# SiLU of the conditioning input placed after the fifth x block's squares on ScalarE

**Profile.** The page is one execution under the profiler, slowest core; times in us unless marked ns, Lnnn a source line. Parts: engine busy times, 40 slices in busy tenths (PEclk is TensorE's granted clock), DMA queues, the critical chain, the costliest instruction groups (busy, mean ns, idle before and its releaser), DMA issues.

```text
span 595.2 us, 9604 instructions; the slowest of 8 cores (586.7 to 595.2 us)
## 1 busy us (share of the span) xinstructions
PE 571.2 (96%) x3861; PEld 465.4 (78%) x3861; DVE 300.9 (51%) x658; ACT 171.1 (29%) x422; POOL 52.9 (9%) x89
## 2 busy tenths in 40 slices
PE   3698999999999999999999999999999999999998
PEld 1233445555455677799999999999999999999998
DVE  0284159343444698889777756612244388310000
ACT  0353456423323422233333210002533332320000
POOL 1453221122332000000000000000000000000000
PEclk9899999999999999999999999999999999999999
DMA  8948999459643964779999999996998749998000
GB/s 240 338 147 278 306 306 336 181 165 335 248 151 140 307 250 159 266 244 319 339 346 344 346 324 338 334 363 211 312 348 317 274 185 317 327 348 309 11 11 11
DMA packets 31852, 155.20 MB, mean 261 GB/s; under 512 B 6512, under 2 KB 11264, under 8 KB 14656
## 3 DMA queue, kind: packets, MB, share of 16 engines
q1 hardware_dynamic: 30960, 154.19, 76.7%
q10 hardware_dynamic: 848, 0.40, 0.3%
HBM read 153.73 MB, written 0.85 MB: 260 GB/s over the span
## 4 chain that ended last, share of the span: by engine, by line
PE 84%; DMA 6%; DVE 4%; ACT 3%; issue 1%; POOL 1%; SPq 0%; ACTq 0%; DVEq 0%
PE psum L1437 51%; PE psum L1306 7%; PE psum L1410 5%; PE psum L1210 5%; DMA w_in<-in_w_in 3%; PE psum L1173 2%; DMA norm_g<-in_norm_g 2%; PE psum L1366 2%; DMA cacheT<-in_cacheT 1%; DVE row_junk L821 1%; PE psum L1393 1%; PE psum L1321 1%; PE psum L1377 1%; PE psum L1218 1%; PE psum L1250 1%
## 5 line engine op out<-in xcount | busy, mean ns | idle before, releaser
L821 DVE CUSTOM_DVE_ANT_0 row_junk<-ring,c_rows,ada_b 128x1024 bf16<-128x1024 f32 x64 | 80.4, 1280 | 0.1
L957 DVE SCALAR_TENSOR_TENSOR x<-psum,mod,x 128x128 f32<-128x128 f32 x64 | 15.7, 288 | 102.6 <-PE psum L1437 102.6
L650 ACT ACTIVATE relu<-scaled 128x128 f32<-128x128 f32 (+1 forms) x128 | 38.2, 347 | 86.7 <-DVE scaled L982 86.7
L1437 PE MATMUL psum<-hT,ring 128*128 128x146 f32 x416 | 54.6, 288 | 0.1
L982 DVE TENSOR_TENSOR scaled<-psum,rs_own 128x146 f32<-128x146 f32 x80 | 24.8, 309 | 58.3 <-PE psum L1437 57.8
L1437 PEld LDWEIGHTS psum<-hT,ring 128*128 128x128 f32 x416 | 52.7, 189 | 0.4 <-ACT hT L634 0.3
L1437 PE MATMUL psum<-hid,ring 128*128 128x144 f32 x384 | 48.0, 286 | 0.0
L1437 PEld LDWEIGHTS psum<-hid,ring 128*128 128x128 f32 x384 | 47.4, 190 | 0.0
L1306 PE MATMUL psum<-w_uk,cacheT 128*128 128x512 f32 x64 | 33.3, 668 | 14.3 <-DMA cacheT<-in_cacheT 9.2
L1210 PE MATMUL psum<-w_in,xall 128*128 128x320 f32 (+1 forms) x144 | 41.2, 437 | 2.0 <-DMA w_in<-in_w_in 2.0
L1210 PEld LDWEIGHTS psum<-w_in,xall 128*128 128x128 f32 (+1 forms) x144 | 25.0, 179 | 17.4 <-issue 8.3
(11 more groups left out here) (246 smaller groups left out, 981.5 us busy)
## 6 DMA issues: line engine op xcount, KB each, us to landing
ring<-in_pieces SPq DMA_DIRECT2D x52, 1024.0 KB, 13.8
ring<-in_ada_rows SPq DMA_DIRECT2D x16, 1024.0 KB, 7.3
wide_cache<-in_pieces SPq DMA_DIRECT2D x6, 1024.0 KB, 14.7
wide_keys<-in_pieces SPq DMA_DIRECT2D x6, 1024.0 KB, 15.6
wide_cqT<-in_pieces SPq DMA_DIRECT2D x6, 1024.0 KB, 15.7
wide_ckv_tok<-in_pieces SPq DMA_DIRECT2D x6, 1024.0 KB, 17.1
wide_junk<-in_pieces SPq DMA_DIRECT2D x6, 1024.0 KB, 18.0
wide_ckvT<-in_pieces SPq DMA_DIRECT2D x6, 1024.0 KB, 15.7
```

The costliest lines, as they stand in the source:

```text
L650: ins = act.activation(out[:, c0:c1], t[:, c0:c1], func, bias=t[:, OWN + v:OWN + v + 1])
L821: dve.tensor_tensor_reduce(row_junk[:, n % 2, :], homes[HOME[PIECES + i]][:, half * D:(half + 1) * D], c_rows[:, :, v], 1.0, ada_b[:, bloc ...
L957: ins = dve.scalar_tensor_tensor(x[:, m, c0:c1], bank_of(g)[:, c0:c1], per_k(gate, m, v), x[:, m, c0:c1], ALU.mult, ALU.add)
L1437: mm = pe.matmul(bank_of(g, width), w[:, n % 8 * P:(n % 8 + 1) * P], operand[:, k, :], start=k == 0, stop=k == kt - 1)
```

**Starting point.**

| | us |
|---|---|
| median of three runs | 600.49 |
| the profiled execution, time | 597.13 |
| its span, slowest core (core 1) | 595.2 |
| the spans of all cores | 586.7 to 595.2 |
| PE busy | 571.2 (96%) |
| DVE busy | 300.9 (51%) |
| ACT busy | 171.1 (29%) |

**Reference program.**

```python
def ada_modulation(c, w, b):
    m = jax.nn.silu(c) @ w + b
    return jnp.split(m, 6, axis=-1)

def modulated_norm(x, g, shift, scale):
    return rmsnorm(x, g) * (1 + scale[:, None, :]) + shift[:, None, :]

def mla_keys(ckv, w_uk, g_kn):
    return rmsnorm(jnp.einsum('bkl,lhd->bkhd', ckv, w_uk), g_kn)
...
        sh1_p, sc1_p, gt1_p, sh2_p, sc2_p, gt2_p = ada_modulation(c_prompt, ada_w[i], ada_b[i])
...
        h_p = modulated_norm(x_p, norm1_g[i], sh1_p, sc1_p)
...
        x_p = x_p + gt1_p[:, None, :] * m_p
```

**Change tried.** The two SiLU instructions of ScalarE, with the waits for their operands (`c_in`: four small transfers, norm_g the last; `const_set`: the constants), go from ahead of the loop over the x blocks into its sixth pass, ahead of the squares of block 5. Nothing else changes.

```diff
             act.wait_ge(cacheT_0_in[0], 16)
             for dst, src in ((c_cols[:], io["c_cols"]), (ident[:], io["ident"]), (ada_b[:], io["ada_b"]), (norm_g[:], io["norm_g"])):
                 act.dma_start(dst, src).then_inc(c_in, 16)
-            act.wait_ge(c_in, 16 * 4)
-            act.wait_ge(const_set, 1)
-            act.activation(c_silu[:, :, 0:2], c_cols[:], ACT.Silu).then_inc(c_ready, 1)
-            act.activation(c_cols[:], c_cols[:], ACT.Silu).then_inc(c_ready, 1)
             for k in range(KT):
+                if k == 5:
+                    act.wait_ge(c_in, 16 * 4)
+                    act.wait_ge(const_set, 1)
+                    act.activation(c_silu[:, :, 0:2], c_cols[:], ACT.Silu).then_inc(c_ready, 1)
+                    act.activation(c_cols[:], c_cols[:], ACT.Silu).then_inc(c_ready, 1)
 
                 act.wait_ge(x_in[k], 16)
                 if k >= 2:
                     act.wait_ge(xsq_used, k - 1)
                 act.activation(xsq_all[:, k % 2, 0:LATE], xall[:, k, 0:LATE], ACT.Square).then_inc(xsq_ready, 1)
                 if k in KN_AFTER_X:
                     kn_squares(KN_AFTER_X[k])
```

**Effect.** Change in run time: -0.9%.

The changed kernel takes 0.991 of the time of the kernel before (95% interval 0.9883 to 0.9938), so about 5.4 us less: 592.9, 593.26, 593.44 and 594.1 us, a mean of 593.4, against a mean of 598.8 us (596.57 to 600.49).

A forecast was written before the change was run, and what follows sets the result against it. TensorE, busy for 96% of the span, was taken to bound the kernel; closing its 5.03 us gap gains 5.0 us, most of it reaching the end, giving 595 us, between 589.5 and 600, with 0.88 for within 2%.

The forecast's parts named there:

- the 5.0 that were counted: TensorE's standstill after its first two key products: without the gap it goes on at 18.44 us, 5.0 us gained.
- the first key squares start near 14 us: ScalarE, first 40 us: square 0 from 13.1 us, first key squares near 14 us, the second by about 19.5 us.
- The pace of the matmuls behind the gap: TensorE's key products: 24 matmuls in 12.26 us, 4.1 us a product, so the third ends near 22.5 us.
- SiLU behind the fifth block is nearly free: ScalarE: two operations of 0.2 us, perhaps with a table load, where it waits for products anyway; operands landed at 21.66 us.
- w_in and the ring move along with the gain: Ring release moves with the squares, from 32.34 to near 27 us; w_in lands earlier, its 1.98 us wait about unchanged.
- the way to the other side: Bandwidth-bound w_in and ring come no earlier, the 5 us become waiting, late key squares add 2 us: about 602 us.
- Most of the 5 us reaches the end: Stages behind the key products: nothing there is tied to a fixed time, so most of the 5 us shortens the kernel.

**Why the prediction was right in time and direction, and where its steps missed.**

It forecast 595 us and 0.9% less; the ratio is 0.991 (0.9883 to 0.9938), and at full clock the changed kernel took 592.9 to 594.1 us. That the number came so close is in part luck. On the core that was slowest before, the gap was worth 6.4 us and not the 5.0 that were counted, and 6.1 us of it reached that core's end; but after the change another core, which gained only 1.2 us, is the slowest, and the slowest span fell from 595.2 to 591.1 us in the two profiled executions.

- **Main cause.** ScalarE takes its instructions in order. In the kernel before it waited for four small transfers, of which SiLU needed one, ahead of all its squares. The first squares of a key product, which set free the PSUM bank that TensorE's third key product needs, came at 22.41 us on the slowest core, and TensorE stood still for 5.03 us after two key products (16 matmuls). The change takes that wait away from ahead of the squares. With the wait alone put back, and SiLU left behind the fifth block, the cores at full clock took 590.1 us in the mean and 595.3 at most, as the kernel before (590.6 and 595.2). With SiLU in its old place and only the wait shortened, by asking for its input early and waiting for that alone, they took 587.6 us and 590.0 at most. The prediction had this step right: the gap is gone, and on that core the 40 key matmuls run in one row. It let the first key squares start near 14 us; x came later in the profiled execution and they started at 15.80 us, still ahead of 18.44 us, when TensorE needed the bank.

- **The pace of the matmuls behind the gap was taken over unchanged, and this missed 1.5 us.** The step was 24 matmuls in 12.26 us, or 4.1 us a product, both before and after. The granted clock behind the gap was 0.87 in the mean on the slowest core: 0.50 from 25 to 27 us (its level of 1.2 GHz) and 1.00 from 28 us on (2.4 GHz). Without the gap it stayed at 1.00, and the 40 matmuls together took 19.92 us in place of 9.21 + 12.26 = 21.47. With the wait put back, 24 matmuls took 12.26 us again on a core with a gap of 4.21 us. So the gap cost 5.03 + 1.55 us, less 0.19 us of a longer wait for the sum of squares (0.45 to 0.64): 6.39 us, which is what the first adaLN product, the next stage on TensorE, gained on that core (31.64 to 25.25 us behind the first key matmul). Not every core paid this: behind gaps of 1.48 and 2.93 us on two cores of the kernel before, the 24 matmuls took 10.57 us, while with the wait put back they took 12.26 us behind a gap of 2.56 us on one core. What decides between these is not shown.

- **That SiLU behind the fifth block is nearly free was right.** The prediction counted two operations of 0.2 us and perhaps a table load, in a stretch where ScalarE waits for products. The load is there, 1.28 us, and the time with SiLU late or first is the same (587.3 and 587.6 us in the mean, on two chips, each with its input early). On TensorE only the wait for the sum grew, by 0.19 us. The Trainium skill, page "ScalarE: Activation LUTs", section "What ACT_TABLE_LOAD costs", gives 1283 ns for the load and about 1380 ns more for a drain; the trace agrees on the load, but from the end of the squares (23.95 us) to SiLU (25.26 us) only 1.31 us pass, so no such drain is seen here.

- **That w_in and the ring move along with the gain was only half right.** The ring is the set of buffers for the adaLN weights, and w_in, the weights of the stage behind, is asked for when a place in the ring comes free. The prediction let these transfers come earlier by as much as the engines, and named their bandwidth only as the way to the other side, at 602 us. On the slowest core w_in was asked for 6.3 us earlier (36.92 in place of 43.25 us), as the step said, but its first transfer took 16.4 us in place of 15.1. So w_in was first used 5.1 us earlier; its wait fell from 1.98 to 0.85 us, and new waits for three ring pieces (1.06, 0.40 and 0.61 us) took 2.07 us. Over the eight cores 5.4 us had been gained at the first adaLN product and 3.3 us at the first w_in product. Between 34 and 58 us the DMA share on that core rose from 0.23, 0.73 and 0.85 to 0.98, 0.92 and 1.04: the transfers had no idle time left in which they could have come still earlier. The Trainium skill, page "HBM Reference", section "Specifications (TRN2)", gives about 358 GB/s for a core when both of a pair load; these three stretches moved 318, 294 and 294 GB/s, less than that. That bytes are the limit was not shown: with 1 MB less ahead of w_in the transfer engines of one core stayed as busy, at 236 GB/s, and the mean at full clock moved by 0.3 us.

- **"Most of the 5 us reaches the end" held for the slowest core, not for the others.** The prediction took its sum from one core, where the gap was 5.03 us; over the eight cores it was 1.48 to 5.03 us. The core that was slowest before gained 6.1 us from its first key matmul to its end. The mean core gained 2.4 us, and two cores 0.3 us or less. One of these had the shortest gap. The other had gained 3.4 us when it first used w_in; then it waited 2.9 us (1.3 before) for the sum that needs the late columns of x, and the matmuls behind that wait took 5.40 us at a granted clock of 0.68, where 3.70 us were seen at 1.00. The metric is the slowest core, so a change that helps the latest core most is worth more than its mean: the spans before, 586.7 to 595.2 us, closed up to 586.3 to 591.1.

**What to carry to other kernels.**

A wait that an instruction takes at the head of an in-order engine is paid by all that stands behind it, whatever the instruction itself costs: ask which of the awaited transfers it needs, and what its followers wait for. Before carrying a gain to the end, look at the share of the transfer engines in the stretch that moves earlier: an idle stretch can be used once, and beyond it part of a gain may turn into waits for weights. Where the metric is the slowest of several cores, work out the sum on that core and look at the spread as well as the mean.

**What the runs showed of the hardware that was not expected.**

- Behind an idle gap of 5.03 us the granted clock of TensorE was 0.50 from 25 to 27 us and 1.00 from 28 us on, 0.87 over the 12.72 us, and 24 matmuls took 12.26 us; without a gap it was 1.00. So this gap cost 1.55 us more than its own length. On another core a wait of 2.9 us was followed by a clock of 0.68 over 5.40 us, 1.7 us more than at 1.00. The length of the gap alone does not tell: 2.93 us on one core cost nothing more (24 matmuls in 10.57 us), and 2.56 us on another, with the wait put back, was followed by 12.26 us.
- Two transfers with rows of 4 KB in place of 8 KB kept the transfer engines as busy (0.97 against 0.99 on the same core) at 236 in place of 328 GB/s; the packets of 4 KB took 0.36 us each in the mean, those of 8 KB beside them 0.37.
- Square ran under the table loaded for the first squares and under that of SiLU, and needed no load of its own after it: moving SiLU added one load (1.28 us) and not two. The Trainium skill, page "ScalarE: Activation LUTs", section "Table sets: the hidden batching unit", says that cheap functions (relu, copy, identity, abs) are in every set as filler; Square behaves like one of them here.
